# A two-layer, four-branch block on one core: sums added up on GpSimd, an earlier wait, thinner filling of an attention, and modulation groups moved

### What does this kernel compute?

```python
def block_attention(q, k, v):
    ...
        s = jnp.einsum('bqkgd,bskd->bkgqs', qi.astype(jnp.float32), kf) * scale
        p = jax.nn.softmax(s, axis=-1)
        return jnp.einsum('bkgqs,bskd->bqkgd', p, vf)
...
def _mla_heads(p, q_gain, kv_gain, w_q_up, w_kv_up, rows, cols):
    b, t, _ = p.shape
    cq, ckv, kr = _split(p, (B_Q_LORA, B_KV_LORA, B_ROPE))
    q = (rms_norm(cq, q_gain) @ w_q_up).reshape(b, t, B_HEADS, B_NOPE + B_ROPE)
    kv = (rms_norm(ckv, kv_gain) @ w_kv_up).reshape(b, t, B_HEADS, B_NOPE + B_V)
...
def _rwkv_prepare(z, mu, w0, w_decay, a0, w_aaa, w_gate, k_k, k_a):
    ...
    zp = jnp.pad(zf, ((0, 0), (1, 1), (0, 0)))
    zf = zf + (0.5 * (zp[:, :-2] + zp[:, 2:]) - zf) * f(mu)
    r, k, v, w_lo_f, w_lo_b, a_lo_f, a_lo_b, g_lo = _split(
        zf, (C_W, C_W, C_W, C_DECAY_LORA, C_DECAY_LORA, C_AAA_LORA, C_AAA_LORA, C_GATE_LORA))
    heads = lambda u: u.reshape(b, t, C_HEADS, HEAD_DIM)
    kk = heads(k * f(k_k))
    kk = kk / jnp.maximum(jnp.sqrt(jnp.sum(kk * kk, -1, keepdims=True)), 1e-12)
...
def _layer(x, xc, rows, cols, mod_lat, mod_ctx, lp, last):
    sh1, sc1, gt1, sh2, sc2, gt2 = jnp.split(mod_lat, 6, axis=-1)
    ...
    p_l = modulate(rms_norm(x, lp['g_norm1']), sh1, sc1) @ lp['w_in']
    p_c = modulate(rms_norm(xc, lp['g_norm1']), csh1, csc1) @ lp['w_in']
    ...
    oa = gqa_mixer(...)
    ob = mla_mixer(...)
    oc = rwkv_mixer(...)
    od = nat_mixer(...)
    x = x + gt1 * _merge((oa[0], ob[0], oc[0], od[0]), g_l, lp['w_branch'], lp['w_out'])
    x = x + gt2 * _mlp(modulate(rms_norm(x, lp['g_norm2']), sh2, sc2), lp['w_mlp1'], lp['w_mlp2'])
    ...
def reference(...):
    for l in range(DEPTH):
        mod_lat = (jax.nn.silu(c) @ w_ada[l] + b_ada[l])[:, None, :]
        mod_ctx = (jax.nn.silu(c_ctx) @ w_ada[l] + b_ada[l])[None, None, :]
        ...
        x, xc = _layer(x, xc, rows, cols, mod_lat, mod_ctx, lp, l == DEPTH - 1)
    return rms_norm(x, g_final)
```

### What does the change do?

Four edits. (1) In `stage_b` GpSimd now adds up all squares of a group (three tiles, then two), so that TensorE makes the token sums from one tile a group instead of two, and waits for the last add. (2) ScalarE's part of the pair preparation waits for all three panels of the pair to be mixed, not for the first; VectorE's later wait for the same is gone. (3) Attention D of layer 1 gets 3 filler steps an iteration, not 5; what is left of the filler follows the attention. (4) Group 9 of layer 1's modulation moves out of layer 0's MLP to the norm between the layers, and group 10 moves from there to the norm ahead of layer 1's MLP, beside group 11.

```diff
--- before.py
+++ after.py
@@ -863,7 +863,7 @@
         taken = {u: 11 + n for n, u in enumerate(ups)}
         groups = ((0, 3, B_QL, "b_q", nq), (3, 2, B_KVL, "b_kv", T))
         squared, normed, rotated, k_filled, added, inverted = (sem("b_" + n, t) for n, t in (
-            ("squared", 5), ("normed", 5), ("rotated", 3), ("k_filled", 1), ("added", 1), ("inverted", 2)))
+            ("squared", 5), ("normed", 5), ("rotated", 3), ("k_filled", 1), ("added", 3), ("inverted", 2)))
         width = [nq] * 3 + [T] * 3
 
         def pool(e):
@@ -872,7 +872,14 @@
             yield from idle(15)
             e.wait_ge(squared.h, squared.at(2))
             nc.gpsimd.tensor_tensor(sq[:, 0, :nq], sq[:, 0, :nq], sq[:, 1, :nq], ALU.add).then_inc(added.h, 1)
-            yield from idle(39)
+            yield from idle(8)
+            e.wait_ge(squared.h, squared.at(3))
+            e.wait_ge(added.h, added.at(1))
+            nc.gpsimd.tensor_tensor(sq[:, 0, :nq], sq[:, 0, :nq], sq[:, 2, :nq], ALU.add).then_inc(added.h, 1)
+            yield from idle(17)
+            e.wait_ge(squared.h, squared.at(5))
+            nc.gpsimd.tensor_tensor(sq[:, 3, :], sq[:, 3, :], sq[:, 4, :], ALU.add).then_inc(added.h, 1)
+            yield from idle(14)
             e.wait_ge(rotated.h, rotated.at(1))
             for hd in range(8):
                 p = nc.gpsimd.tensor_copy(k[64:96, hd, :], kr[64:96, :])
@@ -881,15 +888,11 @@
 
         def pe(e):
             def sums(g):
-                nw = groups[g][4]
+                j0, _, _, _, nw = groups[g]
                 ps = b.take(e)
-                for last, j in enumerate(((0, 2), (3, 4))[g]):
-                    if g == 0 and not last:
-                        e.wait_ge(added.h, added.at(1))
-                    else:
-                        e.wait_ge(squared.h, squared.at(j + 1))
-                    for tt in range(nw // P):
-                        p = mm(ps[:, 2 * tt:2 * tt + 2], sq[:, j, tt * P:(tt + 1) * P], ones[:, 0:2], not last and tt == 0, last == 1, check=True)
+                e.wait_ge(added.h, added.at(2 + g))
+                for tt in range(nw // P):
+                    p = mm(ps[:, 2 * tt:2 * tt + 2], sq[:, j0, tt * P:(tt + 1) * P], ones[:, 0:2], True, True)
                 p.then_inc(b.full.h, 1)
 
             def spread_norm(g):
@@ -1360,7 +1363,7 @@
 
         def prep_act(e):
 
-            e.wait_ge(mixed.h, n_z - 2)
+            e.wait_ge(mixed.h, n_z)
             if attended is not None:
                 e.wait_ge(attended[0].h, attended[0].at(attended[1]))
             if out_done.at(-1) > 0:
@@ -1454,7 +1457,6 @@
                     yield
             p.then_inc(s_op.h, 1)
             yield
-            e.wait_ge(mixed.h, n_z)
             for d in range(2):
                 p = nc.vector.tensor_tensor(ar[:, d, :, 1, :], incl(d), chunked(r), ALU.mult)
                 if d == 0:
@@ -2088,7 +2090,7 @@
             attended = None
         else:
             rest = [whole(lora_stage), whole(first_stage)]
-            weave(att, rest, [5] * att.steps)
+            weave(att, rest, [3] * att.steps)
             fill(rest, 1000)
             attended = d_done
         pairs, projected = [], [None]
@@ -2136,10 +2138,10 @@
         place(stage)
         stage, sums = stage_out(l, tok, at["y"], summed, x_again if l == 0 else None, scanned, at["rstd"])
         place(stage)
-        def late_group(g, bank):
-            return stage_ada(1, [g], (f"row_{bank}", [bank]), (f"turn_{bank}", [bank]))
-
-        behind = [late_group(8 if l == 0 else 11, 7)]
+        def late_groups(groups):
+            return [stage_ada(1, [g], ("row_" + "ab"[g % 2], [7 - 4 * (g % 2)]), ("turn_" + "ab"[g % 2], [7 - 4 * (g % 2)])) for g in groups]
+
+        behind = late_groups([8] if l == 0 else [10, 11])
         place(behind[0], 1)
         norm, scaled = stage_scale(f"norm2_{l}", l, tok, 6, sums)
         place(norm)
@@ -2151,12 +2153,9 @@
         place(stage, 8)
         for late in behind:
             place(late)
-        if l == 0:
-            place(stage, 16)
-            place(late_group(9, 3))
         place(stage)
         if l == 0:
-            behind = [late_group(10, 3)]
+            behind = late_groups([9])
             place(behind[0], 1)
             norm, scaled = stage_scale("norm1_1", 1, full_row, 6, sums)
             place(norm)
```

### What does the profiler show before the change?

One profiled execution on the slowest core, in us unless ns is written; L12 is line 12 of the kernel. 1 busy time (PEld: TensorE's weight loads), 2 busy tenths in 40 slices (PEclk: granted clock), 3 DMA queues, 4 the chain that ended last, 5 costly groups with the idle time before them and its releaser, 6 DMA issues. The chain is left out here.

```text
span 2524.2 us, 48210 instructions
## 1 busy us (share of the span) xinstructions
PE 2448.4 (97%) x21704; PEld 1501.4 (59%) x21704; DVE 810.3 (32%) x1659; ACT 590.2 (23%) x1237; POOL 164.7 (7%) x149
## 2 busy tenths in 40 slices
PE   6999999999999999999999999999999999999998
PEld 4554654455555554444444444655667667888887
DVE  2552324254553532121000001532454556421101
ACT  3263323122222311020000001352333333211100
POOL 0000000120201200000000000000011211100000
PEclk9999999999999999999999999999999999999999
DMA  7102111223232324223222223212122112245443
GB/s 284 59 18 70 47 55 47 100 98 121 73 133 78 135 102 159 76 100 108 75 75 75 78 80 138 84 59 84 59 76 69 58 56 69 70 135 174 150 151 108
DMA packets 64395, 238.91 MB, mean 95 GB/s; under 512 B 7008, under 2 KB 8048, under 8 KB 63424
## 3 DMA queue, kind: packets, MB, share of 16 engines
q1 hardware_dynamic: 61824, 220.23, 25.7%
q0 software_dynamic: 2368, 15.61, 1.7%
HBM read 234.76 MB, written 1.05 MB: 93 GB/s over the span
## 5 line engine op out<-in xcount | busy, mean ns | idle before, releaser
L420 PE MATMUL psum<-normed,panel_ring 128*128 128x512 f32 (+1 forms) x3136 | 1132.8, 512 | 3.0 <-ACT normed L651 1.8
L420 PEld LDWEIGHTS psum<-normed,panel_ring 128*128 128x128 f32 x3136 | 580.6, 191 | 439.0 <-issue 391.8
L420 PE MATMUL psum<-arena,panel_ring 128*128 128x512 f32 (+1 forms) x1792 | 596.1, 488 | 1.8 <-ACT arena L1135 1.8
L420 PE MATMUL psum<-arena 64*64 64x64 f32 (+5 forms) x13528 | 511.8, 246 | 23.9 <-issue 7.7
L420 PEld LDWEIGHTS psum<-arena 64*64 64x64 f32 (+2 forms) x13528 | 355.0, 137 | 234.6 <-issue 168.2
L420 PEld LDWEIGHTS psum<-arena,panel_ring 128*128 128x128 f32 x1792 | 335.7, 190 | 230.5 <-issue 206.9
L718 DVE TENSOR_REDUCE softmax_stats<-psum 128x1 f32<-128x512 f32 (+1 forms) x144 | 83.6, 599 | 171.6 <-PE psum L420 170.3
L743 ACT ACTIVATE arena<-psum,softmax_stats 128x512 f32<-128x512 f32 (+1 forms) x144 | 87.6, 612 | 211.7 <-PE psum L701 102.4
L1917 DVE TENSOR_TENSOR arena<-arena 128x512 f32<-128x512 f32 (+1 forms) x64 | 35.8, 559 | 296.6 <-ACT arena L1904 296.6
L1793 DVE SCALAR_TENSOR_TENSOR arena<-psum,modulation,arena 128x256 f32<-128x256 f32 x24 | 10.9, 480 | 313.9 <-PE psum L420 313.9
L1904 ACT ACTIVATE arena<-psum 128x512 f32<-128x512 f32 (+1 forms) x64 | 31.4, 490 | 294.5 <-PE psum L420 294.5
(11 more groups left out here) (163 smaller groups left out, 1377.3 us busy)
## 6 DMA issues: line engine op xcount, KB each, us to landing
panel_ring<-panels SPq DMA_DIRECT2D x398, 512.0 KB, 3.5
arena<-panels SPq DMA_DIRECT2D x16, 512.0 KB, 14.8
arena<-small_b POOLq DMA_DIRECT2D x2, 2176.0 KB, 8.9
arena<-bias_d POOLq DMA_DIRECT2D x2, 2048.0 KB, 9.9
arena<-x_t SPq DMA_DIRECT2D x2, 1024.0 KB, 7.2
arena<-x_t POOLq DMA_DIRECT2D x1, 2048.0 KB, 14.6
arena<-const_r POOLq DMA_DIRECT2D x2, 800.0 KB, 6.5
arena<-small_c POOLq DMA_DIRECT2D x2, 768.0 KB, 4.5
```

What stands on the lines that cost most here:

```text
L420: return nc.tensor.matmul(out, lhsT, rhs, start=start, stop=stop, skip_group_check=check)
```

### How fast was the old version?

| | |
|---|---|
| time, median of 3 runs (lowest to highest) | 2527.9 us (2525.98 to 2529.91) |
| profiled execution: time, span | 2525.98 us, 2524.2 us |
| TensorE matmul busy | 2448.4 us (97%), 21704 instructions |
| TensorE weight load busy | 1501.4 us (59%) |
| VectorE, ScalarE, GpSimd busy | 810.3, 590.2, 164.7 us |
| TensorE waits for the copied modulation rows | 15.6 us, 23 times |
| panel load, 512 KB, issue to landing, median | 3.5 us, 398 loads |
| mean granted clock of TensorE | 0.993 |

### Did it help?

Run time went up by 1.1%.

The changed kernel takes 2553.41 us (median of 4 runs, 2550.5 to 2554.97) against 2528.33 us for the kernel before: 1.0107 times the time, 95% interval of the ratio 1.0093 to 1.0121. By the two medians it is 25.1 us slower, more than twice the 11 us that were forecast. The ratio is a little higher than that of the medians (1.0099); all 13 executions of the changed kernel have a mean of 2555.4 us. By the ratio the change costs 27.1 us, between 23.5 and 30.6.

What follows compares the result with a forecast made beforehand. TensorE sets the time, busy 2448.4 of 2524.2 us. Terms of 4.2, 2.6, 2.5 and 3.2 us sum to 12.5, hidden waits swallowing one or two: 2539 us, range 2531 to 2547, slower 0.82.

Steps and rivals of the forecast that it cites:

- The clock was not in the sum: Whole kernel: the forecast's sum has four terms of waits, 12.5 us, and none for TensorE's granted clock.
- The sums in stage_b: Normalisation sums: a GpSimd add stands between last square and second sum; three places lose 1.1 us, one 0.7: +4.2 us.
- The earlier wait of ScalarE: Pair preparation: square waits for the last panel's mixing; first pair of layer 0 loses 2.2 us, layer 1 0.4: +2.6 us.
- Three filler steps in attention D: Attention D of layer 1: each iteration loses 0.9 to 1.7 us of cover; estimated +2.5 us.
- Groups 10 and 11 in a row: Ahead of the last MLP: eight panels through a ring of six stall TensorE 3.9 us; 0.7 us wait goes: +3.2 us.
- hidden waits would swallow one or two terms: Across the 12.5 us sum: hidden waits should swallow one or two of these microseconds.
- the rival of a gain of 7 us: Attention D keeps cover, panels already in ring, 3 us of removed products count: about 2521 us; faster by over 0.2%: 0.07.

### Why the kernel became slower, and why by more than twice the forecast

The change makes the kernel 25.1 us slower by the medians (27.1 us, 1.07%, by the ratio over more executions) because it puts slower engines and the weight stream ahead of TensorE, which was busy 97% of the time. About 18 us are new waits of TensorE and 10 to 12 us are TensorE at half its clock, mostly behind them: the mean granted clock fell from 0.993 to 0.989. These two come from means over executions, mean clock x span (the time "at full clock") and (1 - mean clock) x span (the time "by the clock"), against executions of the kernel before that were 1 to 3 us shorter than those beside the changed kernel, and add up to 28 to 30 us for that reason. The forecast was 2539 us, right in direction, wrong in size: it summed 12.5 us of waits, priced one of them at half and left the clock out.

**The clock was not in the sum.** This is the step that failed most: the forecast put the clock at nothing, without a reason. With the waits as they measured, 18 us, and no clock the sum would have given about 2546 us, just inside the range of 2531 to 2547. In the traces TensorE's granted clock is 1.00 or 0.50, and in the changed kernel it fell to 0.50 behind the new waits of 2.77, 1.37, 2.41 and 1.91 us. Idle time isn't the only thing that it follows: with the modulation groups moved but kept apart it fell once when TensorE had been busy for 11.21 of 11.40 us. Behind a wait of 2.77 us for a GpSimd add the clock was 0.51 for seven microseconds, in which TensorE was busy throughout: 3.4 us lost. Over all executions, (1 - mean clock) x span was 16 to 18 us for the kernel before and 28 us for the changed one. With the GpSimd sums alone the kernel was 11.2 us slower, 6.6 of them by the clock. When TensorE ran unread products through the same waits, the clock stayed at 1.00 at all four places in the trace, the mean loss to the clock fell by 4.4 us and the kernel was 2.9 us faster by the medians, more work and all, though the intervals of the two times overlap. The length of a wait doesn't decide it alone: the same wait of 2.12 us cost nothing more in one profile, and in another eight microseconds at a mean of 0.57 followed, and one idle stretch that the change doesn't touch (1.12 and 0.57 us of waits near 563 us) kept the full clock in the kernel before and lost it in the changed one. So the clock's part is a mean over many waits and executions, not a fixed price of each. The Trainium skill, "TensorE: Matmul & The Clock Gate", section "What's actually happening", says that the clock has just two states, 1.2 and 2.4 GHz, set by how busy the array has been lately, and that the same kernel can show a different number of slow matmuls from run to run. The stretches here, 0.50 or 1.00 and not behind every equal wait, agree. The one behind 11.21 busy us in 11.40 doesn't follow from how busy the engine looks in the trace.

**The sums in stage_b: +4.2 us forecast.** The idea was that a GpSimd add now stands between the last square and the sum and that the removed products had been covering the square. Right, and right in size as far as the waits go: with this edit alone the kernel lost 4.3 us at full clock, from four waits of 2.12, 2.77, 1.37 and 2.41 us less the 3 us of products. The Trainium skill, "GPSIMD Engine Reference", section "Elementwise — side-by-side cycle accounting", has an add of two tensors of 2048 elements a partition take 1.96 times as long on GpSimd as on VectorE. Here an add of 128x512 took 1.04 to 1.27 us on GpSimd and 0.68 us on VectorE, 1.5 to 1.9 times.

**The earlier wait of ScalarE: +2.6 us forecast.** The idea was that the square of a pair, which TensorE waits for, starts only when the pair's last panel is mixed, so that the first pair of layer 0 loses 2.2 us and that of layer 1 0.4. Right for layer 0: alone the edit cost 2.7 us at full clock, with one wait of 1.9 us there. At all other pairs, layer 1's first among them, TensorE had no wait for the square.

**Three filler steps in attention D: +2.5 us forecast.** This term was mis-sized. The estimate of 2.5 us stood on one iteration that had waited 0.41 us for the exponential, and it left out the end of the attention. With the three fillers alone five iterations waited 0.35, 0.35, 1.54, 0.37 and 1.27 us for the exponential, and the end of the attention, where no scores cover the copies, waited another 1.77 us for ScalarE. Alone the edit cost 5.6 us at full clock. The fillers that were moved behind the attention gave nothing measurable of it back.

**Groups 10 and 11 in a row: +3.2 us forecast.** The idea was that the last two panels of group 11 are loaded only when group 10's products end, a stall of 3.9 us, less 0.7 us for a transpose. Right in mechanism, and somewhat short in size. TensorE uses up four panels of 512 KB in about 2.2 us, and the six slots that the weight panels stream through hold one group and a half, so group 11, which needs all its four panels to start, waited 5.2 us. Alone the edit cost 5.5 us by the means, 2.7 at full clock and 2.8 by the clock; in its trace the clock was already at half during the last part of the wait, so that about 1.4 us of what is counted as the clock's are the wait itself. With the two groups three panels apart TensorE waited for no panel there and nothing of the cost could be measured.

**That hidden waits would swallow one or two terms, and the rival of a gain of 7 us** (the attention keeps its cover, the panels are already loaded and only the removed products count). Neither came: the four parts alone add up to 15.3 us at full clock and 10.1 by the clock, 25.4 in all, and together they cost 25.1 by the medians and 27.1 by the ratio. Within the scatter the parts add up, as they sit in different stretches of one engine's program. The changed kernel has 18.2 us at full clock where the parts give 15.3; the 2.9 us between are no more than the scatter of such a sum. What stays open is what decides that the clock falls behind one wait and not behind an equal one.

### What carries over to other kernels?

In a kernel whose TensorE is busy 97% of the time, price new waits of about 2 us or more on it as the waits plus a part for the clock: here 10 to 12 us beside 18. Before work is taken off the busiest engine, see what it covered: here 3 us of small sums hid most of the waits for the last squares, and a slower engine's adds in their place cost 11 us. And look at a filler's cover at every iteration and at the end of the attention, and at how many ring slots a burst takes, not at averages.

### What did the runs show of the hardware?

- A busy TensorE ran at half its clock behind waits of 1.4 to 2.8 us, and lost 1.7 or 3.4 us at each such place. The same wait had this effect in one execution and not in another.
- Behind 11.40 us in which it was busy for 11.21, TensorE's clock was once at 0.51 for 3.40 us too.
- With unread products of 2.75 us in the wait of 2.77 us the clock was at 1.00 behind it.
- Even in the kernel before, (1 - mean clock) x span was 16 to 18 us of 2524, of which about 3 fall in the last 8 us, where TensorE has little to do.
